# One pass over the router's query weights for five token tiles, three tiles chosen in it, an even spread over the dense dots

## Chip, cores, metric

One core of a Trainium2 chip runs the whole program. The metric is device time in microseconds (us) of one execution. Everything is float32.

## What is computed

The model has two layers. Each is a token mixer followed by a PEER expert mixer, and the change touches only the expert mixer, which runs twice (layer 0 and layer 1). 640 tokens (five tiles of 128; D = 1024) each choose 16 of 16384 single-neuron experts in each of 8 heads:

```python
def peer(h, w_q, subkeys, u_tab, v_tab):          # w_q 1024x2048, u_tab and v_tab 16384x1024
    q = (ht @ w_q).reshape(T, 8, 2, 128)
    s = jnp.einsum('thpd,hpnd->thpn', q, subkeys)
    s1, i1 = lax.top_k(s[:, :, 0], 16)
    s2, i2 = lax.top_k(s[:, :, 1], 16)
    cand = s1[..., :, None] + s2[..., None, :]     # 256 sums, a top 16 of them again
    sc, pos = lax.top_k(cand.reshape(T, 8, 256), 16)
    eidx = jnp.take_along_axis(i1 * 128 + i2, pos)
    gate = jax.nn.softmax(sc, axis=-1)
    a = gelu(einsum('td,tkd->tk', x, u_tab[eidx]))
    y = einsum('tk,tkd->td', gate * a, v_tab[eidx])
```

## The kernel before

`peer` treats the five token tiles in two ways. Tiles 0 and 1 (`GATHERED = 2`) are **gathered**: for each of their 256 picks (128 of each tile: 8 heads by 16) the pool queue (GpSimd) gathers one row of peer_u and one of peer_v for each of the 128 tokens, 0.524 MB a gather. DVE takes the dot product (`meet`) and adds the weighted row (`add_row`, 14 picks later, `LAG`). Tiles 2 to 4 are **dense**: all 16384 experts are computed for 384 tokens, and unchosen ones get a gate of zero. So the peer phase of a layer has three stages on TensorE (PE):

1. **Queries.** `project(c)` makes chunk c of 16 of the queries from w_q, `score(c)` multiplies it by the subkeys, one matmul a token tile. w_q is streamed twice: once for the two gathered tiles (256 columns a matmul), then again for the three dense tiles (384 columns). DVE chooses for tile 0 beside the first pass, and decodes it, and for tile 1 beside the second. A float32 matmul shows as two MATMUL records, each with its LDWEIGHTS.
2. **Dense dots.** 128 steps (`STEPS`). A step is `dots_of(i)`: 8 matmuls of 384 columns (16 records) on a block of peer_u that DVE has transposed (`turn(i)`, two buffers, so `turn(i + 2)` waits until `dots_of(i)` is done). ACT takes the gelu and stores the step's activations in HBM. In the same steps DVE makes the one-hot matrices of the dense tiles' choices (`one_hot`, 48 groups of 8 tokens), ACT scales them, PE multiplies them (`place_gates`, 16 records a group) and ACT stores the gates in HBM.
3. **Dense outputs.** 128 steps of 6 matmuls of 512 columns on peer_v (L1530), with weights that DVE multiplies from the reloaded activations and gates (`weigh`, L1748).

What sets the order around the change is a table written by hand, one entry a step i. In `before` the dots are cut into four stages of 32 steps: `head_at` says in which step DVE chooses which part of which head (tiles 2, 3, 4 in stages 0, 1, 2), `decode_at` puts a tile's `decode` in the first three steps of a stage, `groups_at` puts the 16 groups of a tile in the stage behind it, and `pace` says how many picks have been met by the end of step i. DVE runs in order: in loop i `turn(i + 2)`, then decode, one-hots, choosing, then `weigh`, meets and added rows.

`choose` is two parts a head (two top-16 of 128 scores; the top-16 of the 256 sums), `decode` three parts a tile (two big parts that look indices up, a small one that ends the softmax and, for a gathered tile, writes the indices the pool queue waits for). Choices of a tile are kept in a `Best` of 768 words; `best[0]` and `best[1]` are in h and mod_scale. The sync queue (SP) issues all loads in order: w_q quarters, peer_u blocks (three slots), then gates, activations and peer_v.

Of the kernel before, what the change touches and what calls it, by code (L numbers as in the profile page):

```python
# [16 lines left out]
ACT = mybir.ActivationFunctionType  # L17
# [1177 lines left out]
def query_slots(s, m):  # L1195
    return two_slots(m, s, (U_ROW_AT, U_ROW_AT + s.KD * 512)), \
        two_slots(m, s, (LATE_AT + s.KD * 512, LATE_AT)), \
        m.arena[:, KEYS_AT:KEYS_AT + 2 * s.HEADS * P].rearrange("p (c k) -> p c k", k=P)

def first_queries(s, m, a, l):

    slots, _, keys = query_slots(s, m)

    def early(sp):
        m.early.load(sp, 2, keys, a.peer_subkeys[l].rearrange("h s n k -> n (h s) k"))
        for i in range(2):
            for q in range(4):
                m.early.load(sp, 3 + i, slots[i][32 * q:32 * q + 32], quarter(a.peer_w_q[l], i, q))
    return early  # L1210

STAGE = 32
STEPS = 4 * STAGE
LAG = 14
FIRST_PICKS = 12

def groups_at(i):

    stage, r = divmod(i, STAGE)
    first, steps = 16 * (stage - 1), 20 if stage == 3 else 26
    if i < 0 or not 1 <= stage <= 3 or not 5 <= r < 5 + steps:
        return range(0)
    return range(first + 16 * (r - 5) // steps, first + 16 * (r - 4) // steps)

def head_at(i):

    stage, r = divmod(i, STAGE)  # L1230
    return (stage, (r - 4) // 3, (r - 4) % 3) if stage < 3 and 4 <= r < 28 and (r - 4) % 3 < 2 else None

def decode_at(i):

    stage, r = divmod(i, STAGE)
    return (stage - 1, r) if 1 <= stage <= 3 and r < 3 else None

def pace(i):  # L1240

    stage, r = divmod(i, STAGE)
    if i < 0:
        return FIRST_PICKS if i == -1 else 0
    if stage == 0:
        return 12 + 9 * (r + 1) // 8
    if stage in (1, 2):
        return 48 + 16 * (stage - 1) + (r + 1) // 2
    if stage == 3:
        return 80 + 9 * (r + 1) // 8  # L1250
    return 116 + 6 * (i - STEPS + 1) // 5

# [16 lines left out]
def peer(nc, s, m, a, l):  # L1269
# [19 lines left out]
    slots, late_slots, keys = query_slots(s, m)  # L1289
    keysT = m.shift[:].rearrange("p s (c n) -> p (s c) n", n=P)  # L1290
    spare = m.scale[:].rearrange("p b d -> p (b d)")
    q_cur = spare[:, 0:2 * ND].rearrange("p (b n) -> p b n", b=2)
# [9 lines left out]
    assert ACT_AT + ACT_SLOTS * ND <= ARENA and LATE_AT + 2 * KD * 512 <= ARENA  # L1302
# [31 lines left out]
    free.append(2 * ND)  # L1334
    best = [Best(take), Best(take_spare)]
# [22 lines left out]
    with phase(nc, f"q_full q_out s_full s_out keys_full keys_out w_landed*2 late_landed*2 u_landed*{U_SLOTS} u_ready dots_full "  # L1358
# [4 lines left out]
        def _(sp):  # L1363
# [9 lines left out]
            for n in range(2):  # L1373
                load_w(late_slots[n], n, S.late_landed[n])
# [3 lines left out]
            for n in range(2, LOADS):  # L1378
                sp.wait_ge(S.q_full, CHUNKS + 4 * (n - 1))
                load_w(late_slots[n % 2], n, S.late_landed[n % 2])  # L1380
            sp.wait_ge(S.q_full, CHUNKS + 12)
            for i in range(U_SLOTS):
                load_u(i)
# [64 lines left out]
        def _(pe):  # L1448
            def project(c, late):
                n, at = c // 4, c + CHUNKS * late  # L1450
                if late:
                    pe.wait_ge(S.late_landed[n % 2], 64 * (n // 2 + 1))
                elif n < 2:
                    m.early.wait(pe, 3 + n)
                else:
                    pe.wait_ge(S.w_landed[n % 2], 64)
                if at >= 2:
                    pe.wait_ge(S.q_out, at - 1)
                first, end = (N0, N) if late else (0, N0)
                w = late_slots[n % 2] if late else slots[n % 2]  # L1460
                for k in range(KD):
                    mm = pe.matmul(m.ps[:, c % 2, 0:end - first], w[:, k, c % 4 * P:(c % 4 + 1) * P],  # L1462
                                   m.hT[:, k, first:end], start=(k == 0), stop=(k == KD - 1))
                mm.then_inc(S.q_full, 1)

            def score(c, late):
                at = c + CHUNKS * late
                pe.wait_ge(S.q_out, at + 1)
                if at == 0:
                    pe.wait_ge(S.keys_out, 4)  # L1470
                if at >= 2:
                    pe.wait_ge(S.s_out, at - 1)
                for t in range(DENSE if late else GATHERED):
                    mm = pe.matmul(m.ps[:, 2 + c % 2, t * P:(t + 1) * P], q_cur[:, c % 2, t * P:(t + 1) * P], keysT[:, c],
                                   start=True, stop=True)
                mm.then_inc(S.s_full, 1)
# [32 lines left out]
            for at in range(2 * CHUNKS):  # L1509
                project(at % CHUNKS, at // CHUNKS)  # L1510
                if at >= 1:
                    score((at - 1) % CHUNKS, (at - 1) // CHUNKS)
            score(CHUNKS - 1, 1)
            pe.wait_ge(S.s_out, 2 * CHUNKS)
            for i in range(STEPS):
                dots_of(i)
                if decode_at(i - 2) is not None and decode_at(i - 2)[1] == 2:
                    turn_choice(decode_at(i - 2)[0])
                for n in groups_at(i - 2):
                    place_gates(n)  # L1520
# [15 lines left out]
        def _(act):  # L1536
            def query_out(c, late):
                at = c + CHUNKS * late
                act.wait_ge(S.q_full, at + 1)
                if at >= 2:  # L1540
                    act.wait_ge(S.s_full, at - 1)
                n = ND if late else N0
                nc.scalar.activation(q_cur[:, c % 2, 0:n], m.ps[:, c % 2, 0:n], ACT.Copy).then_inc(S.q_out, 1)

            def scores_out(c, late):
                act.wait_ge(S.s_full, c + CHUNKS * late + 1)
                t0, t1 = (GATHERED, T) if late else (0, GATHERED)
                src = m.ps[:, 2 + c % 2, 0:(t1 - t0) * P].rearrange("p (t n) -> p t n", n=P)
                nc.scalar.activation(scores[:, t0:t1, c // 2, c % 2], src, ACT.Copy).then_inc(S.s_out, 1)
# [55 lines left out]
            for at in range(2 * CHUNKS):  # L1605
                query_out(at % CHUNKS, at // CHUNKS)
                if at >= 1:
                    scores_out((at - 1) % CHUNKS, (at - 1) // CHUNKS)
                if at == CHUNKS + 4:
                    softmax(0)  # L1610
            scores_out(CHUNKS - 1, 1)
            softmax(1)
            for i in range(LAST):
                if i < STEPS:
                    for n in groups_at(i - 3):
                        gates_out(n)
                    gelu(i)
                    store_acts(i)
                    if decode_at(i) is not None and decode_at(i)[1] == 0:
                        softmax(GATHERED + decode_at(i)[0])  # L1620
                    if decode_at(i - 3) is not None and decode_at(i - 3)[1] == 2:
                        choice_out(decode_at(i - 3)[0])
                    for n in groups_at(i - 1):
                        apply_gate(n)
                for half in halves_by(i - 1):
                    activate(half)

        @block.vector
        def _(dve):
# [10 lines left out]
            def choose(t, h, b, part):  # L1640
# [3 lines left out]
                if part == 0:  # L1644
                    dve.wait_ge(S.s_out, CHUNKS * (t >= GATHERED) + 2 * h + 2)
                    for p in range(2):
                        best16(scores[:, t, h, p], rest[:, p], top[:, p], at[:, p])
                    return
# [59 lines left out]
            def turn(i):  # L1708
                dve.wait_ge(S.u_landed[i % U_SLOTS], 64 * (i // U_SLOTS + 1))
                if i >= 2:  # L1710
                    dve.wait_ge(S.dots_full, i - 1)
                else:
                    dve.wait_ge(S.q_full, 2 * CHUNKS)
# [35 lines left out]

            for h in range(H):  # L1750
                for part in range(2):
                    choose(0, h, best[0], part)
# [3 lines left out]
            for h in range(H):  # L1756
                for part in range(2):
                    choose(1, h, best[1], part)
                if h >= 2:
                    for p in range(2 * (h - 2), 2 * (h - 1)):  # L1760
                        meet(p)
            for part in range(3):
                decode(1, best[1], part)
                if part < 2:
                    turn(part)
            for i in range(LAST):
                if i + 2 < STEPS:
                    turn(i + 2)
                if i < STEPS:
                    if decode_at(i) is not None:  # L1770
                        t, part = decode_at(i)
                        decode(GATHERED + t, best[0], part)
                    for n in groups_at(i):
                        one_hot(n)
                    if head_at(i) is not None:
                        t, h, part = head_at(i)
                        choose(GATHERED + t, h, best[0], part)
# [529 lines left out]
```

## Time and profile before

| | |
|---|---|
| three runs | 4705.1 us median (4697.94 to 4714.69) |
| profiled execution | 4705.65 us, its span 4703.6 us |
| PE, DVE, ACT, POOL busy | 90%, 69%, 20%, 29% |
| queries, layer 0 and layer 1 | from 722 to 878 us, from 2962 to 3119 us |
| dense dots | from 895 to 1705 us, from 3136 to 3945 us |
| dense outputs | from 1718 to 2430 us, from 3960 to 4672 us |
| PE's mean granted clock | 0.947 of full speed |

A busy share is a mean over stages with different limits, so the views by stage and the idle time in front of PE's matmuls say more. "Idle before" is the time in which the engine stood still ahead of instructions of that group, with who released it. The two layers behave alike; the rows are mostly of layer 0. Times in a timeline are starts from the span's start; PE's records are pipelined, so the distance of two starts is what a matmul costs, not its own length.

### The profile page before, as it was taken

The page shows a single profiled execution, that of the slowest core. Times are in us where ns is not written, and L with a number is a line of the kernel's source. Part 1 is how long each engine was busy: PE and PEld are TensorE (multiplying, and loading weights), DVE is VectorE, ACT ScalarE, POOL GpSimd, SP SyncE. Part 2 cuts the span into 40 slices and gives each one's busy share as a digit, 9 for nine tenths or more (in the row PEclk, how much of TensorE's full clock was granted, in tenths as well). Part 3 has the DMA queues.
Part 4 walks back from the last instruction along what each step waited for, and adds up shares of the span by engine and source line. Part 5 has one row for each costly group of instructions (what it writes and reads, how often), then busy time and mean ns, then how long its engine had stood idle before and what let it go on. Part 6 is the DMA issues. An engine that isn't in the chain of part 4 may idle for free. (4 is left out here: it accounts for less than half of the span.)

```text
span 4703.6 us, 42696 instructions
## 1 busy us (share of the span) xinstructions
PE 4235.0 (90%) x14022; PEld 2378.3 (51%) x14022; DVE 3236.7 (69%) x5798; ACT 928.1 (20%) x2006; POOL 1367.3 (29%) x1267
## 2 busy tenths in 40 slices
PE   7997789898999989999979699988899998999997
PEld 2556747555656644444433344754566664444443
DVE  3885746898888866556550554689888886656555
ACT  1112212102534520000010242210244442000000
POOL 0003600242111435445410331023211134445442
PEclk9998889999999999999989599999999999999998
DMA  6650035799988999999960003479998899999995
GB/s 206 206 179 24 4 106 108 208 302 265 256 221 240 335 368 392 384 382 388 384 241 24 21 1 85 96 205 306 265 256 218 250 313 368 392 381 392 383 390 218
DMA packets 590541, 1147.79 MB, mean 244 GB/s; under 512 B 52025, under 2 KB 366521, under 8 KB 584047
## 3 DMA queue, kind: packets, MB, share of 16 engines
q1 hardware_dynamic: 383416, 493.73, 35.4%
q0 software_dynamic: 147456, 536.94, 32.7%
q10 hardware_dynamic: 59448, 114.40, 6.9%
q8 instruction: 113, 1.85, 0.2%
q14 instruction: 108, 0.88, 0.1%
HBM read 1040.74 MB, written 104.14 MB: 243 GB/s over the span
## 5 line engine op out<-in xcount | busy, mean ns | idle before, releaser
L1483 PE MATMUL ps<-hT,arena 128*128 128x384 f32 x4096 | 1376.9, 495 | 118.9 <-DVE arena L1714 118.6
L1483 PEld LDWEIGHTS ps<-hT,arena 128*128 128x128 f32 x4096 | 780.1, 193 | 663.1 <-DVE arena L1714 112.3
L1423 POOL DMA_INDIRECT arena<-in_peer_v,small x512 | 550.8, 1076 | 1443.8 <-DVE mod_shift L1741 1353.9
L1419 POOL DMA_INDIRECT arena<-in_peer_u,small x512 | 593.6, 1159 | 780.4 <-DVE tail L1723 452.0
L1530 PE MATMUL ps<-arena 128*128 128x512 f32 x1536 | 696.2, 615 | 97.9 <-DMA arena<-in_peer_v 97.9
L1530 PE MATMUL ps<-arena,mod_scale 128*128 128x512 f32 x1536 | 664.4, 592 | 0.0
L1741 DVE SCALAR_TENSOR_TENSOR mod_shift<-arena,tail,mod_shift 128x1024 f32<-128x1024 f32 x508 | 651.5, 1282 | 13.9 <-DMA arena<-in_peer_v,small 1.7
L1723 DVE CUSTOM_DVE_ANT_0 arena<-arena,h 128x1024 f32<-128x1024 f32 x512 | 616.6, 1213 | 16.3 <-DMA arena<-in_peer_u,small 13.2
L1530 PEld LDWEIGHTS ps<-arena 128*128 128x128 f32 x1536 | 301.2, 198 | 491.2 <-issue 490.2
L1530 PEld LDWEIGHTS ps<-arena,mod_scale 128*128 128x128 f32 x1536 | 291.8, 190 | 367.4 <-issue 367.4
L1748 DVE TENSOR_TENSOR arena<-arena 128x384 f32<-128x384 f32 x128 | 71.2, 556 | 544.4 <-DMA arena<-act_rows 544.4
L1714 DVE STREAM_TRANSPOSE arena<-arena 128x1024 f32<-128x1024 f32 x256 | 317.7, 1241 | 167.1 <-PE ps L1483 110.5
L1559 ACT ACTIVATE arena<-ps 128x384 f32<-128x384 f32 x256 | 125.8, 491 | 969.3 <-PE ps L1483 968.8
L1462 PE MATMUL ps<-hT,arena 128*128 128x256 f32 (+1 forms) x1024 | 287.2, 434 | 0.1
L1599 ACT ACTIVATE tail<-tail 128x8 f32<-128x8 f32 x64 | 13.3, 207 | 1345.1 <-DVE tail L1723 1340.6
L1578 ACT ACTIVATE arena<-arena,h 128x128 f32<-128x128 f32 x768 | 234.9, 388 | 48.0 <-ACT arena L1559 35.1
L1462 PEld LDWEIGHTS ps<-hT,arena 128*128 128x128 f32 x1024 | 190.7, 191 | 71.7 <-DMA arena<-in_peer_w_q 0.3
L578 PE MATMUL ps<-hT,arena 128*128 128x512 f32 x384 | 199.4, 601 | 2.2 <-PEq L70 2.2
L1500 PEld LDWEIGHTS ps<-arena,mod_scale 128*128 128x128 f32 x1536 | 186.3, 192 | 26.3 <-issue 1.7
L786 POOL TENSOR_TENSOR arena<-arena 128x320 f32<-128x320 f32 x56 | 65.1, 1162 | 456.8 <-POOLq L70 405.0
L1588 ACT ACTIVATE arena<-ps 128x512 f32<-128x512 f32 x192 | 185.4, 1062 | 17.3 <-PE ps L1500 17.3
L1500 PE MATMUL ps<-arena,mod_scale 128*128 128x128 f32 x1536 | 187.1, 275 | 0.2 <-ACT arena L1588 0.2
(279 smaller groups left out, 3996.7 us busy)
## 6 DMA issues: line engine op xcount, KB each, us to landing
arena<-in_peer_u SPq DMA_DIRECT2D x1024, 128.0 KB, 5.6
arena<-in_peer_v SPq DMA_DIRECT2D x128, 1024.0 KB, 12.4
act_rows<-arena ACTq DMA_DIRECT2D x256, 192.0 KB, 5.3
gate_rows<-arena ACTq DMA_DIRECT2D x48, 1024.0 KB, 8.0
arena<-gate_rows SPq DMA_DIRECT2D x32, 1536.0 KB, 40.6
arena<-in_w_mod SPq DMA_DIRECT2D x72, 512.0 KB, 3.8
arena<-in_peer_w_q SPq DMA_DIRECT2D x64, 512.0 KB, 11.7
arena<-act_rows SPq DMA_DIRECT2D x32, 768.0 KB, 20.0
```

The source lines that it names most:

```text
L578: pe.matmul(m.ps[:, b, :], lhsT, m.hT[:, k, 0:512], start=first, stop=end)
L1419: pool.indirect_dma_start(u_rows[:, p % U_ROWS], None, u_table, at).then_inc(m.u_landed[p % U_ROWS], 16)
L1423: pool.indirect_dma_start(v_rows[:, p % V_ROWS], None, v_table, at).then_inc(m.v_landed[p % V_ROWS], 16)
L1462: mm = pe.matmul(m.ps[:, c % 2, 0:end - first], w[:, k, c % 4 * P:(c % 4 + 1) * P], m.hT[:, k, first:end], start=(k == 0), stop=(k == KD - 1))
L1483: mm = pe.matmul(m.ps[:, i % 4, 0:ND], u_turned[:, i % 2, k], m.hT[:, k, N0:N], start=(k == 0), stop=(k == KD - 1))
L1500: mm = pe.matmul(m.ps[:, 6 + half, c * P:(c + 1) * P], hot_j[:, n % 2, tok], hot_i[:, n % 2, tok], start=True, stop=True)
L1530: mm = pe.matmul(m.ps[:, o, :], w_in[k // ABLOCK % 2][:, k % ABLOCK, t * P:(t + 1) * P], v_in[v % V_SLOTS][:, k % VBLOCK, half * 512:(half ...
L1578: e = nc.scalar.activation(one, one, ACT.Copy, scale=chosen[:, 2, at:at + 1])
L1588: nc.scalar.activation(gates[:, g % 2, :, at:at + 4].rearrange("p i t -> p t i"), m.ps[:, 6 + half, :].rearrange("p (t i) -> p t i", t=4), ...
L1714: dve.transpose(u_turned[:, i % 2].rearrange("p c (m a) -> p m c a", m=4), u_raw[:, i % U_SLOTS].rearrange("p m (c b) -> p m c b", b=32)). ...
L1723: dve.tensor_tensor_reduce(row, row, m.h[:, p // P], 1.0, 0.0, ALU.mult, ALU.add, dots[:, half % 2, j:j + 1]).then_inc(S.dotted, 1)
L1741: dve.scalar_tensor_tensor(y, row, by, y, ALU.mult, ALU.add).then_inc(S.dve_added, 1)
```

## The change

- One pass over w_q for all five tiles: each of the 128 weight blocks of `project` is used for a matmul of 512 columns and one of 128; `score(c)` has five tile matmuls; ACT copies 640 columns instead of 256 or 384. The second stream of w_q, its slots and its semaphore are gone.
- The first three peer_u blocks are loaded at once, ahead of w_q blocks 2 and 3 on SP, and DVE turns the first two before it begins to choose.
- In the pass DVE chooses for tiles 0, 1 and 2, head by head (a third `Best`, in words that the one-hots use later), then decodes tile 0. Tile 1 is decoded in steps 0 to 2 of the dots, tile 2 in 3 to 5, tile 3 in 40 to 42, tile 4 in 80 to 82. Tiles 3 and 4 are chosen in steps 8 to 38 and 46 to 76, a part every second step. The 16 groups of a tile take 29 steps, from steps 10, 47 and 87.
- `pace`: no picks are met before the dots (there were 12) or in their first six steps, then 0.9 a step, up to 110 at the end of the dots (there were 116), then 1.25 a step (there were 1.2).

```diff
@@ the tables (head_at, decode_at and groups_at follow these constants)
-STAGE = 32
-STEPS = 4 * STAGE
+STEPS = 128
 LAG = 14
-FIRST_PICKS = 12
+DECODE_FROM = {1: 0, 2: 3, 3: 40, 4: 80}
+PLACE_FROM, PLACE_STEPS = {2: 10, 3: 47, 4: 87}, 29
+CHOOSE_FROM = {3: 8, 4: 46}
...
 def pace(i):
 
-    stage, r = divmod(i, STAGE)
-    if i < 0:
-        return FIRST_PICKS if i == -1 else 0
-    if stage == 0:
-        return 12 + 9 * (r + 1) // 8
-    if stage in (1, 2):
-        return 48 + 16 * (stage - 1) + (r + 1) // 2
-    if stage == 3:
-        return 80 + 9 * (r + 1) // 8
-    return 116 + 6 * (i - STEPS + 1) // 5
+    if i < STEPS:
+        return max(0, 9 * (i - 4) // 10)
+    return 110 + 5 * (i - STEPS + 1) // 4
@@ SP
-            for n in range(2):
-                load_w(late_slots[n], n, S.late_landed[n])
+            for i in range(U_SLOTS):
+                load_u(i)
             for n in range(2, LOADS):
                 sp.wait_ge(S.q_full, 4 * (n - 1))
                 load_w(slots[n % 2], n, S.w_landed[n % 2])
-            for n in range(2, LOADS):
-                sp.wait_ge(S.q_full, CHUNKS + 4 * (n - 1))
-                load_w(late_slots[n % 2], n, S.late_landed[n % 2])
-            sp.wait_ge(S.q_full, CHUNKS + 12)
-            for i in range(U_SLOTS):
-                load_u(i)
@@ PE, project(c) and score(c)
                 for k in range(KD):
-                    mm = pe.matmul(m.ps[:, c % 2, 0:end - first], w[:, k, c % 4 * P:(c % 4 + 1) * P],
-                                   m.hT[:, k, first:end], start=(k == 0), stop=(k == KD - 1))
+                    lhsT = w[:, k, c % 4 * P:(c % 4 + 1) * P]
+                    pe.matmul(m.ps[:, b, :], lhsT, m.hT[:, k, 0:512], start=(k == 0), stop=(k == KD - 1))
+                    mm = pe.matmul(m.ps[:, b + 1, 0:N - 512], lhsT, m.hT[:, k, 512:N], start=(k == 0),
+                                   stop=(k == KD - 1))
...
-                for t in range(DENSE if late else GATHERED):
+                for t in range(T):
@@ DVE, ahead of the loop over the steps
+            for i in range(2):
+                turn(i)
             for h in range(H):
-                for part in range(2):
-                    choose(0, h, best[0], part)
+                for t in range(GATHERED + 1):
+                    for part in range(2):
+                        choose(t, h, best[t], part)
             dve.wait_ge(S.iota_made, 2)
             for part in range(3):
                 decode(0, best[0], part)
-            for h in range(H):
-                for part in range(2):
-                    choose(1, h, best[1], part)
-                if h >= 2:
-                    for p in range(2 * (h - 2), 2 * (h - 1)):
-                        meet(p)
-            for part in range(3):
-                decode(1, best[1], part)
-                if part < 2:
-                    turn(part)
```

## Rows read from the trace of the kernel before

**Rows 1.** Groups of layer 0's dots; behind | idle before them, releaser
```profile
L1483 PE MATMUL ps<-hT,arena 128*128 128x384 f32 x2048 | 689.7, 495 | 59.4 <-DVE arena L1714 59.4
...
L1714 DVE STREAM_TRANSPOSE arena<-arena 128x1024 f32<-128x1024 f32 x128 | 158.8, 1241 | 83.9 <-PE ps L1483 59.4 <-DMA arena<-in_peer_u 24.2 <-DVE small L1692 0.2
```

**Rows 2.** The same view, layer 1's dots
```profile
L1483 PE MATMUL ps<-hT,arena 128*128 128x384 f32 x2048 | 687.2, 494 | 59.5 <-DVE arena L1714 59.2
```

**Rows 3.** The same view, layer 0's dense outputs
```profile
L1530 PE MATMUL ps<-arena 128*128 128x512 f32 x768 | 348.0, 615 | 48.0 <-DMA arena<-in_peer_v 48.0
```

**Rows 4.** Stretches: length; PE, PEld, DVE, ACT, POOL busy (count); clock, DMA share, GB/s
```profile
783.00:878.00 95.00, 95.00 (x364) 60.73 (x362) 85.30 (x277) 17.93 (x36) 24.59 (x22) 1.00 0.64 175
895.00:1087.00 192.00, 176.18 (x515) 100.08 (x516) 170.52 (x350) 16.73 (x37) 69.62 (x64) 0.96 0.96 283
1750.00:2200.00 450.00, 422.52 (x954) 184.84 (x954) 267.39 (x380) 2.51 (x12) 220.76 (x191) 0.97 1.03 386
```

**Rows 5.** Timeline of PE, layer 0's queries and first dots: start, length
```profile
722.00 2.32 PE L1462 MATMUL ps<-hT,arena 128*128 128x256 f32 x10
...
835.53 0.83 PE L1474 MATMUL ps<-mod_shift,mod_scale 128*128 128x128 f32 x6
836.20 5.33 PE L1462 MATMUL ps<-hT,arena 128*128 128x384 f32 x16
841.36 0.83 PE L1474 MATMUL ps<-mod_shift,mod_scale 128*128 128x128 f32 x6
...
876.34 1.68 PE L1474 MATMUL ps<-mod_shift,mod_scale 128*128 128x128 f32 x12
894.93 7.52 PE L1483 MATMUL ps<-hT,arena 128*128 128x384 f32 x16 [16.91 <-DVE arena L1714]
904.08 46.71 PE L1483 MATMUL ps<-hT,arena 128*128 128x384 f32 x144 [1.63 <-DVE arena L1714]
```

**Rows 6.** Timeline of PE in an earlier phase, matmuls of 512 and 128 columns in turn
```profile
204.96 1.02 PE L578 MATMUL ps<-hT,arena 128*128 128x512 f32 x2
...
206.04 1.02 PE L578 MATMUL ps<-hT,arena 128*128 128x512 f32 x2
```

**Rows 7.** Timeline of DVE, decoding tile 0, then head 0 and 1 of tile 1
```profile
796.90 0.29 DVE L1662 TENSOR_TENSOR h<-h 128x128 f32<-128x128 f32 x1
...
806.40 0.96 DVE L1675 TENSOR_TENSOR h<-h,iota 128x768 f32<-128x768 f32 x1
...
816.88 0.29 DVE L1634 MAX8 mod_scale<-arena 128x8 f32<-128x128 f32 x1
...
823.53 0.29 DVE L1634 MAX8 mod_scale<-arena 128x8 f32<-128x128 f32 x1
```

**Rows 8.** Timeline of DVE inside a step: meet, turn, one-hots, added row, turn
```profile
1138.29 1.23 DVE L1723 CUSTOM_DVE_ANT_0 arena<-arena,h 128x1024 f32<-128x1024 f32 x1
1139.44 0.08 DVE L1723 DVE_READ_ACCUMULATOR2_ANT tail<- 128x1 f32 x1
...
1140.61 1.18 DVE L1703 TENSOR_TENSOR mod_scale<-h 128x1024 f32<-128x1024 f32 x1
...
1142.96 1.28 DVE L1741 SCALAR_TENSOR_TENSOR mod_shift<-arena,tail,mod_shift 128x1024 f32<-128x1024 f32 x1
1144.16 1.24 DVE L1714 STREAM_TRANSPOSE arena<-arena 128x1024 f32<-128x1024 f32 x1
```

**Rows 9.** Groups at the first decode in the dots, 1100 to 1200 us
```profile
L1483 PE MATMUL ps<-hT,arena 128*128 128x384 f32 x238 | 81.2, 500 | 10.2 <-DVE arena L1714 10.2
```

**Rows 10.** Groups of the turns in the dots' stage 0, 1000 to 1100 us
```profile
L1714 DVE STREAM_TRANSPOSE arena<-arena 128x1024 f32<-128x1024 f32 x16 | 19.8, 1241 | 12.6 <-DMA arena<-in_peer_u 12.6
```

**Rows 11.** DMA queues from 1520 to 1700 us: packets, MB, share of 16 engines
```profile
q0 software_dynamic: 8704, 31.67, 52.1%
q1 hardware_dynamic: 15389, 13.85, 29.5%
q10 hardware_dynamic: 4951, 13.59, 19.6%
```

## What the change will do to the time

> **What bounds the kernel now.** I read the groups by stage first, for the idle time in front of PE's matmuls. In the dots PE stands still for 59.4 us of layer 0 and 59.5 us of layer 1, always for DVE's turn (L1714) [rows 1, 2]. In the dense outputs it stands still for 48.0 us of a layer for peer_v [rows 3]. The stretches then say what those stages are: from 1750 to 2200 us the DMA engines are full (share 1.03, 386 GB/s), so the outputs go at the pace of the bytes; in the queries PE has no gap and its clock is at the upper level, while DVE is busy for 85.3 of 95 us [rows 4]. The timelines give the single prices. So the bound is PE in the queries, PE with DVE close behind it in the dots (whichever is later at each turn), and DMA in the outputs. I compute layer 0 and double it.
>
> **Queries, PE.** Before: from 722.0 to 876.34 + 1.68 = 878.0, 156.0 us [rows 5]. After, a pair of matmuls with 512 and 128 columns starts 206.04 - 204.96 = 1.08 us after the last (two records of each, other weights every time) [rows 6]; a chunk has 8 pairs, 8.66 us. Its scores are 10 records; 6 take 836.20 - 835.53 = 0.67 us [rows 5], so 1.11 us. 16 x 9.77 = 156.4 us. The columns streamed are the same, and dropping the second stream of w_q frees DMA while nobody waits for it: **+0.6 us** with rounding, a gain of nothing.
>
> **Start of the dots.** Before, PE waits 16.91 us after the queries, then starts `dots_of(0)` at 894.93 [rows 5]. After, turns 0 and 1 are long done, so `dots_of(0)` and `(1)` follow at once; each costs 16 x 46.71/144 = 5.19 us [rows 5], which brings PE to 878.6 + about 1 for the last score copy + 10.4 = 890.0. `turn(2)` stands behind all the choosing on DVE. One head of one tile costs 823.53 - 816.88 = 6.65 us [rows 7], three tiles 19.95 us, while PE brings a head's scores every 2 x 9.77 = 19.5 us. The first head's scores are there after three chunks and two scores, 722 + 26.0 + 2.2 + 1 = 751; DVE is a little slower than PE from then on and ends at 751 + 8 x 19.95 = 911. `decode(0)` takes 816.88 - 796.90 = 20.0 us [rows 7] and the turn 1140.61 - 1139.44 = 1.16 us [rows 8]: `dots_of(2)` can start at 932. PE idles **42.0 us** where it idled 16.9, with two steps in hand. The cover of 20 us of `decode(0)` and of tile 2's choosing is gone because they now lie between the last score and a turn.
>
> **The dots, step by step.** PE: a step 5.19 us; a group of one-hots 16 records of 0.67/6 = 0.11 us, 1.78 us [rows 5]; 16 groups 28.4 us. DVE, from one start to the next [rows 8]: turn 1.16, meet 1.15, added row 1.20, a pair of one-hots 1142.96 - 1140.61 = 2.35 us; so a bare step costs 1.16 + 0.9 x 2.35 = 3.28 us. A part of choosing is 6.65/2 = 3.33 us, the decoding parts 9.5, 8.1 and 1.6 [rows 7]. With two turn buffers DVE can run ahead by at most 5.19 - 1.16 = 4.0 us. In order:
> - Steps 0 to 5, two decodes: from the start of `dots_of(2)` to that of `dots_of(7)` DVE has 9.5 + 8.1 + 1.6 + 9.5 + 8.1 and 5 turns, 42.6 us, PE 5 steps, 26.0: idle **16.6**.
> - Steps 6 to 9: DVE 16.8, PE 20.8, DVE gains 4.0 of slack.
> - Steps 10 to 38: DVE 29 x 3.28 + 15 x 3.33 + 16 x 2.35 = 182.6, PE 29 x 5.19 + 28.4 = 178.9: slack 0.3. Step 39 gives 1.9.
> - Steps 40 to 46, a decode and one part: 45.8 against 36.3: idle **7.3**.
> - Steps 47 to 75: 179.3 against 178.9, idle **0.4**; 76 to 79 bring the slack to 4.0.
> - Steps 80 to 86: 42.2 against 36.3, idle **1.9**. From 87 on PE is the slower one.
> The same sum for a decode before, two heavy loops of 9.5 + 8.1 against slack, is seen as 10.2 us idle [rows 9]. So the even spread does remove waits: past the first decodes 9.6 us are left of the 42.5 that stood behind the start. But 16.6 for the two decodes in a row is new.
>
> **Waits of the turns for peer_u.** Before, they come where DMA is full: 12.6 us in 100 us of stage 0 [rows 10], 24.2 in the layer [rows 1]. After, a step with gates moves 1.8 x 0.524 = 0.94 MB of gathers, 0.524 of peer_u and 0.49 of activations and gates. At the prices of a full stretch (share x 180 us / MB: 2.96, 3.83 and 2.60 us a MB for the queues q0, q1, q10 [rows 11]) that is 2.8 + 2.0 + 1.3 = 6.1 us in a step of 6.2: nearly full, and DVE has no slack there to hide a late block. Bounds: 0 (as if DMA kept up) and 24 (as in the layer before); I take **8**, nearer to the lower end because stage 0 asks for 1.125 picks a step of 5.2 us and this for 0.9 of 6.2.
>
> Idle of PE in the queries' end and the dots: 42.0 + 16.6 + 9.6 + 8 = 76.2 against 59.4, +16.8; with the query terms of 0.6 and 1.0, **+18.4 us a layer**. What the clock costs on top I leave as it is: before, the dots take 1705 - 895 = 810 us for 128 x 5.19 + 48 x 1.78 = 750 of work and 42.5 of idle time, the other 18 going with stretches at the lower clock level (16 records in 7.52 us behind the long wait [rows 5], 0.96 granted in stage 0 [rows 4]). The long wait is followed by one such restart in both kernels.
>
> **Dense outputs.** By the end of the dots 110 picks are met, not 116, and 96 rows added, not 102. These 12 gathers, 6.29 MB, move into the stage that is at the DMA limit: 954/12 = 79.5 steps in 450 us are 5.66 us a step where PE needs 12 records of 0.43 [rows 4]. 6.29 MB at 386 GB/s are **+16.3 us a layer**. Bounds: 0 (they fit in gaps) and 20 (with the clock). I take 16.3: in the row share and bandwidth are flat for 450 us, so bytes set the pace.
>
> **Sum.** 18.4 + 16.3 = 34.7 us a layer, 69.4 in two: 4705.65 + 69.4 = **4775 us**, 1.5% more than the profiled execution, which is 0.5 us over the median of the three.
>
> **Rivals.**
> 1. The outputs take the 12 gathers for free: late gathers wait among themselves and peer_v isn't delayed. For it: PE's waits are only 48.0 us, and DVE has room there. Against: the flat 386 GB/s. Then +18.4 x 2: 4742. The trace can't tell it, since both queues are always filled there. Chance 0.17.
> 2. Faster: the lower clock level in the dots is due to many short waits, and an even load ends it. The place is steps 10 to 127, the price the 18 us a layer above. It decides only if DVE keeps its slack through steps 40 and 80, so that the 9.6 and the 8 us go as well: 35.6 a layer against 34.7 of loss is a draw, 4704; with rival 1's free gathers besides, 4671. Middle 4690. Against it: steps 10 to 38 and 47 to 75 leave DVE under 1 us of slack by the sum. Chance 0.13.
> 3. Worse: DVE waits for peer_u throughout. At stage 0's rate, 12.6 us in 32 steps, over the 80 steps in which DVE has no slack, it is 31 instead of 8: +46 in two layers, 4821. For it: 6.1 of 6.2 us above. Chance 0.12.
> The rest, **0.58**, is the forecast, by its own terms 4750 to 4800.
>
> "The same" is within 0.3%, 14 us, about what a measurement here can tell. Slower by more: the forecast, rivals 1 and 3 and nothing of 2, less a little: 0.82. Same: half of rival 2, 0.07. Faster 0.11. The range of eight in ten: rival 1 with 0 us of waits for peer_u is 4726, rival 3 is 4821 plus the clock's share: 4722 to 4828.
>
> **What would show it.** PE's group L1483 should show about 75 us of idle time in front of it in a layer, of which one gap of about 42 us some 11 us behind the queries, then four gaps of 3 to 5 us. Queries still take 156 us, and the score-to-choice waits of DVE all but vanish after 751. L1530 should wait about 64 us instead of 48 for peer_v, the stretch still at 385 GB/s, with 5.77 us a step. I am wrong if the gap at the start is under 30 us (then DVE had finished earlier than 911), if DVE's turns wait for peer_u over 25 us a layer, or if the outputs take no longer than 712 us.

## The result and the profile after

The changed kernel takes 4738.18 us (4734.09 to 4740.6) against 4701.52 us (4691.49 to 4714.69) for the one before, six runs each: a ratio of 1.0074, 95% interval 1.0059 to 1.0088. It is slower, as forecast, but by 37 us where 69 were forecast. The time lies in the range given; the size was off by nearly a factor of two. The ratios go by fast executions alone; one execution of the kernel called spread below took 9946.3 us, which counts in its median of 4674.87 us and not in its ratio.

The profiled execution took 4740.6 us, its span is 4738.2 us. By stage, from a layer's first query matmul, the two traces give (starts of the first and last matmuls of each stage, us):

| | before, layer 0 / 1 | after, layer 0 / 1 | forecast of the change |
|---|---|---|---|
| queries to the end of the dots | 982.9 / 982.7 | 994.2 / 999.4 | +18.4 |
| from there to the first output matmul | 13.5 / 15.8 | 7.6 / 7.5 | none |
| dense outputs | 711.3 / 711.2 | 721.5 / 722.8 | +16.3 |
| sum | 1707.7 / 1709.7 | 1723.3 / 1729.7 | +34.7 |

So a layer costs 15.6 and 20.0 us more, not 34.7.

The start of the dots, in the timeline of PE after the change (start, length, then the idle time in front and who ended it), beside [rows 5]:

```profile
877.63 2.40 PE L1472 MATMUL ps<-mod_shift,mod_scale 128*128 128x128 f32 x20
880.82 10.59 PE L1481 MATMUL ps<-hT,arena 128*128 128x384 f32 x32 [0.79 <-ACT arena L1547]
932.79 8.14 PE L1481 MATMUL ps<-hT,arena 128*128 128x384 f32 x16 [41.38 <-DVE arena L1708]
943.49 5.43 PE L1481 MATMUL ps<-hT,arena 128*128 128x384 f32 x16 [2.56 <-DVE arena L1708]
952.75 18.83 PE L1481 MATMUL ps<-hT,arena 128*128 128x384 f32 x48 [3.83 <-DVE arena L1708]
975.39 7.12 PE L1481 MATMUL ps<-hT,arena 128*128 128x384 f32 x16 [3.81 <-DVE arena L1708]
```

The two steps in hand run at 880.82, then PE stands still for 41.38 us until turn 2. The next breaks are the two decodings in a row, and at 975.39 `dots_of(7)` starts: 42.6 us after `dots_of(2)`, the forecast figure (42.6 in layer 1 too, 3230.34 - 3187.70). The groups of the dots of both layers (busy, mean ns | idle before) answer [rows 1, 2]:

```profile
L1481 PE MATMUL ps<-hT,arena 128*128 128x384 f32 x2048 | 687.7, 496 | 70.9 <-DVE arena L1708 70.0 <-ACT arena L1547 0.8
...
L1708 DVE STREAM_TRANSPOSE arena<-arena 128x1024 f32<-128x1024 f32 x126 | 156.4, 1241 | 98.8 <-PE ps L1481 84.2 <-DMA arena<-in_peer_u 13.7 <-DVE small L1688 0.4
```

```profile
L1481 PE MATMUL ps<-hT,arena 128*128 128x384 f32 x2048 | 688.6, 496 | 73.8 <-DVE arena L1708 72.9 <-ACT arena L1547 0.8
```

PE's idle time in the dots rose from 59 to 71 and 74 us. The same view up to 1000 us, and then for the middle of the dots (1000 to 1460 us), where DVE was to be as late as PE, gives

```profile
L1481 PE MATMUL ps<-hT,arena 128*128 128x384 f32 x182 | 67.7, 535 | 52.4 <-DVE arena L1708 51.6 <-ACT arena L1547 0.8
...
L1481 PE MATMUL ps<-hT,arena 128*128 128x384 f32 x1163 | 388.7, 493 | 14.8 <-DVE arena L1708 14.8
...
L1708 DVE STREAM_TRANSPOSE arena<-arena 128x1024 f32<-128x1024 f32 x72 | 89.2, 1239 | 23.1 <-PE ps L1481 19.4 <-DMA arena<-in_peer_u 3.6
```

52.4 us of idle time up to there and 14.8 in the middle, with only 3.6 us in which a turn waited for peer_u. The outputs answer [rows 3]:

```profile
L1528 PE MATMUL ps<-arena 128*128 128x512 f32 x768 | 348.9, 616 | 51.1 <-DMA arena<-in_peer_v 51.1
```

The idle time counts the gap ahead of the stage too, 13.1 us of the 48.0 before and 7.1 of the 51.1 after. Inside the stage PE's waits for peer_v rose from 34.9 to 44.0 us, which is nearly all of the stage's 10 us.

### The profile page after: what moved, and what is told of

Its sections match the earlier page's. It is cut to its first block and busy times, and to the rows that moved or that the text cites. A ratio compares the mean times of both kernels' runs of the same rounds, so it can differ in the third digit from the quotient of the medians.

```text
span 4738.2 us, 42480 instructions
## 1 busy us (share of the span) xinstructions
PE 4238.3 (89%) x14022; PEld 2344.3 (49%) x14022; DVE 3236.2 (68%) x5798; ACT 925.0 (20%) x1946; POOL 1360.0 (29%) x1267
## 5 line engine op out<-in xcount | busy, mean ns | idle before, releaser
L1481 PEld LDWEIGHTS ps<-hT,arena 128*128 128x128 f32 x4096 | 783.7, 194 | 685.2 <-DVE arena L1708 158.3
L1423 POOL DMA_INDIRECT arena<-in_peer_v,small x512 | 534.5, 1044 | 1355.7 <-DVE mod_shift L1735 1247.5
L1460 PE MATMUL ps<-hT,arena 128*128 128x512 f32 x512 | 263.0, 595 | 0.0
L578 PE MATMUL ps<-hT,arena 128*128 128x512 f32 x384 | 199.4, 601 | 2.2 <-PEq L70 2.2
L268 DVE SCALAR_TENSOR_TENSOR mod_scale<-arena,silu_c,mod_scale 128x512 f32<-128x512 f32 x252 | 168.7, 744 | 2.4 <-DMA arena<-in_w_mod 2.4
```

The source lines that it names most:

```text
L578: pe.matmul(m.ps[:, b, :], lhsT, m.hT[:, k, 0:512], start=first, stop=end)
L1423: pool.indirect_dma_start(v_rows[:, p % V_ROWS], None, v_table, at).then_inc(m.v_landed[p % V_ROWS], 16)
L1460: pe.matmul(m.ps[:, b, :], lhsT, m.hT[:, k, 0:512], start=(k == 0), stop=(k == KD - 1))
L1481: mm = pe.matmul(m.ps[:, i % 4, 0:ND], u_turned[:, i % 2, k], m.hT[:, k, N0:N], start=(k == 0), stop=(k == KD - 1))
```

## The experiments

Ratios are to the kernel before, run on the same chip. The unchanged change is 1.0074.

**Gathers moved across the boundary.** Both kernels edit the last stretch of `pace` only:

```diff
-    if i < STEPS:
-        return max(0, 9 * (i - 4) // 10)
-    return 110 + 5 * (i - STEPS + 1) // 4
+    if i < 87:
+        return max(0, 9 * (i - 4) // 10)
+    if i < STEPS:
+        return 74 + 42 * (i - 87) // 40            # end104: 74 + 30 * (i - 87) // 40
+    return 116 + 6 * (i - STEPS + 1) // 5          # end104: 104 + 13 * (i - STEPS + 1) // 10
```

> The changed kernel with one edit in its pace: from step 87 on, where DVE has slack, the picks rise to 116 at the end of the dots, as before the change, and then by 1.2 a step. 12 gathers a layer (6.29 MB) go back from the outputs to the dots. Theory A (the outputs' time is their bytes, as predicted): 16.3 us a layer less, 4738 - 33 = 4705, with the outputs of a layer at 712 us. Theory B (the traces: outputs 11 us longer after the change, but the gap at their start 7 us shorter, because DMA carries less at the end of the dots): the two come back together, 4 us a layer, 4730, with a gap of 13 us instead of 7 in front of the outputs. Theory C (gathers are free there): 4738, outputs still 722 us.

> The changed kernel with one edit in its pace, the other way: from step 87 on the picks rise to 104 only, then by 1.3 a step. 12 more gathers a layer move into the outputs. Theory A (bytes): 16.3 us a layer more, 4738 + 33 = 4771. Theory B (partly taken back by a shorter gap): the gap has 7 us left to lose and may lose 2 to 4 of them, outputs +11: 4738 + 16 = 4754. Theory C (free): 4738.

Measured: 4725.04 us, 1.0054 (1.0037 to 1.0071), and 4751.18 us, 1.0101 (1.0084 to 1.0119). The two differ by 24 gathers a layer and 26.1 us, so 12 gathers are worth 6.5 us a layer; against the change itself the ratios give 9 us less and 13 us more. That is Theory B, between its 4 us a layer for end116 and its 8 for end104, and well under half of Theory A's 16.3. The lines of layer 0 are the first output matmul with the gap in front of it and the DMA traffic of the stage: first the kernel before, then the change, then end116, then end104.

```profile
1718.45 22.51 PE L1530 MATMUL ps<-arena 128*128 128x512 f32 x48 [13.08 <-DMA arena<-in_peer_v]
...
DMA packets 121284, 265.14 MB, mean 372 GB/s; under 512 B 6368, under 2 KB 68320, under 8 KB 121260
```

```profile
1725.28 23.28 PE L1528 MATMUL ps<-arena 128*128 128x512 f32 x48 [7.12 <-DMA arena<-in_peer_v]
...
DMA packets 122581, 269.86 MB, mean 374 GB/s; under 512 B 6512, under 2 KB 68464, under 8 KB 122558
```

```profile
1734.37 5.82 PE L1530 MATMUL ps<-arena 128*128 128x512 f32 x8 [10.44 <-DMA arena<-in_peer_v]
...
DMA packets 121215, 264.95 MB, mean 374 GB/s; under 512 B 6361, under 2 KB 68287, under 8 KB 121192
```

```profile
1719.46 10.92 PE L1530 MATMUL ps<-arena 128*128 128x512 f32 x21 [2.07 <-DMA arena<-in_peer_v]
...
DMA packets 124654, 277.11 MB, mean 377 GB/s; under 512 B 6736, under 2 KB 68816, under 8 KB 124631
```

The gap shrinks with the load at the end of the dots: 13.08, 7.12, 10.44 and 2.07 us for 116, 110, 116 and 104 picks. The stage itself takes 711, 722, 708 and 734 us for 265.1, 269.9, 265.0 and 277.1 MB, 372 to 377 GB/s over the stage in all four. So the outputs do follow their bytes, but 24 gathers (12.6 MB) between end116 and end104 cost them 25.8 us, not 33; 8.4 of these come back in the gap, and 4.3 in the queries and dots, which take 998.2 us with 116 picks and 993.9 with 104. There the turns wait 25.6 us for peer_u with 116 picks and 3.1 us with 104. In layer 1 the same three parts are 19.8, 8.0 and -1.5 us, so the sum is again 13 us for 24 gathers, split otherwise.

**Tile 2 not chosen in the pass.**

```diff
-                for t in range(GATHERED + 1):
+                for t in range(GATHERED):
                     for part in range(2):
                         choose(t, h, best[t], part)
...
-                        decode(t, best[t] if t < 3 else best[0], part)
+                        decode(t, best[t] if t < 2 else best[0], part)
```

> The changed kernel without the choosing of tile 2 in the pass: it is left out, so tile 2's choices are wrong, and its decoding reads tile 0's old words. It tells what tile 2's choosing costs where it stands. Theory: DVE then keeps up with the scores and has only head 7 of two tiles (13.3 us) behind the last score; decoding tile 0 and turn(2) end at 915 instead of 932 in the time of layer 0, the gap falls from 41 to about 24 us and nothing later changes: 17 to 18 us a layer, 4738 - 35 = 4703, no slower than the kernel before. Rival (the dots are bound further on, by DVE's sum or DMA, so a late start is made good): gap 24 but under 10 us less in all, 4730. Rival (DVE isn't late because of its sum but waits for scores): gap still over 35, 4738.

Measured: 4709.88 us, 1.0019 (1.0007 to 1.003), 0.55% or 26 us less than the change. PE's start and the group of layer 0's dots:

```profile
880.81 10.59 PE L1481 MATMUL ps<-hT,arena 128*128 128x384 f32 x32 [0.79 <-ACT arena L1547]
917.16 7.42 PE L1481 MATMUL ps<-hT,arena 128*128 128x384 f32 x16 [25.76 <-DVE arena L1708]
...
L1481 PE MATMUL ps<-hT,arena 128*128 128x384 f32 x2048 | 691.2, 497 | 56.8 <-DVE arena L1708 55.9 <-ACT arena L1547 0.8
```

The gap is 25.76 us where 24 were expected, and 26 of the expected 35 us arrive. The rival that a late start is made good would have given under 10; the rival of waits for scores is out. The choosing of tile 2, put ahead of the turn that PE waits for, costs 13 us a layer. This kernel leaves that work out altogether, so 13 us is the price of having it there against not having it; moving it would cost something elsewhere.

**The single pass alone**, with the old tables.

```diff
             for h in range(H):
-                for t in range(GATHERED + 1):
+                for t in range(GATHERED):
                     for part in range(2):
                         choose(t, h, best[t], part)
             dve.wait_ge(S.iota_made, 2)
-            for part in range(3):
-                decode(0, best[0], part)
+            for t in range(GATHERED):
+                for part in range(3):
+                    decode(t, best[t], part)
...
+    if stage == 0:
+        return 9 * (r + 1) // 8
+    if stage in (1, 2):
+        return 36 + 22 * (stage - 1) + 11 * (r + 1) // 16
+    if stage == 3:
+        return 80 + 9 * (r + 1) // 8
+    return 116 + 6 * (i - STEPS + 1) // 5
```

> Half of the change alone: one pass over the query weights for five tiles, in which DVE chooses for tiles 0 and 1 only and then decodes both; one-hots, choosing and decoding of the dense tiles stay in the four stages of the kernel before; picks 36, 58, 80 and 116 at the ends of the stages. Theory: two decodings of 20 us and 13 us of choosing stand behind the last score, so the gap is 882 + 13 + 40 + 1 - 891 = 45 us where it was 17, and the dots lose at the three decodings as before; the kernel is then 4720 to 4735, slower than before by the single pass alone, and the new tables aren't what costs. Rival (the single pass is harmless and the new tables with two decodings in a row and tile 2 in the pass cost the time): 4705.

Measured: 4737.15 us, 1.0085 (1.0068 to 1.0102), just above the 4720 to 4735 expected.

```profile
879.42 10.59 PE L1478 MATMUL ps<-hT,arena 128*128 128x384 f32 x32 [0.79 <-ACT arena L1544]
934.95 25.48 PE L1478 MATMUL ps<-hT,arena 128*128 128x384 f32 x70 [44.94 <-DVE arena L1706]
...
L1478 PE MATMUL ps<-hT,arena 128*128 128x384 f32 x2048 | 686.5, 494 | 78.7 <-DVE arena L1706 77.7 <-ACT arena L1544 0.8
```

The gap is 44.94 us, as worked out. The whole loss is there without any of the new tables: the pass costs it, because two passes let DVE decode tile 0 beside the second one, and one pass puts every decoding behind the last score. The new tables move time more than they cost it: from the first query matmul to the end of the dots pass_only takes 8.7 and 6.4 us a layer longer than the change, and from there to the end of the outputs, with 116 picks met in the dots and not 110, 4.2 and 5.8 us less.

**Tile 0 decoded in the steps.**

```diff
-            for part in range(3):
-                decode(0, best[0], part)
...
-DECODE_FROM = {1: 0, 2: 3, 3: 40, 4: 80}
-PLACE_FROM, PLACE_STEPS = {2: 10, 3: 47, 4: 87}, 29
-CHOOSE_FROM = {3: 8, 4: 46}
+DECODE_AT = {0: (0, 1, 2), 1: (3, 4, 5), 2: (6, 7, 8), 3: (43, 44, 45), 4: (83, 84, 85)}
+PLACE_FROM, PLACE_STEPS = {2: 13, 3: 50, 4: 90}, 29
+CHOOSE_FROM = {3: 11, 4: 49}
```

> The changed kernel with tile 0's decoding taken from ahead of the loop into steps 0 to 2 of the dots, and tile 1's, tile 2's and all other entries of DVE's table three steps later; lumps still stand next to each other. DVE's order of work is the same but for three turns brought forward. Theory (what counts is how many turns stand ahead of DVE's work after the last score): PE has three steps more done when DVE has finished the same work, 3 x 5.2 = 15.6 us a layer, and the later part isn't longer: 4738 - 31 = 4707; gap at the start about 22 us. If only spacing heavy parts helps (theory of the spread kernel's last 33 us): the same 4707, since the spread kernel was at 4675. Rival (DVE's sum or DMA makes up for it): 4738.

Measured: 4718.75 us, 1.0047 (1.0031 to 1.0063), by the ratios 13 us less than the change; in the traces the layers are 9.9 and 14.9 us shorter.

```profile
913.51 7.48 PE L1482 MATMUL ps<-hT,arena 128*128 128x384 f32 x16 [22.24 <-DVE arena L1708]
...
L1482 PE MATMUL ps<-hT,arena 128*128 128x384 f32 x2048 | 692.7, 498 | 57.5 <-DVE arena L1708 56.7 <-ACT arena L1548 0.8
```

The gap is 22.24 us, as expected, but by the medians less than half of the 31 us arrive, 6 to 7 us a layer. The traced execution is the fastest of its six (4707.02 us), so the 9.9 and 14.9 us of the traces are more than the kernel gives as a rule. Single executions can't be compared to 10 us: the stretch between the two layers' peer phases, the same work in every kernel, took from 520 to 533 us in the traces. The gap that is gone is partly waited for again at the lumps behind it: in layer 0 it fell by 19.1 us and the idle time of the whole dots by 13.4.

**The same work, spread.** In addition, head 7 of tiles 1 and 2 moves into steps 0 and 1, and a light step stands between two heavy ones.

```diff
+LATE = {0: (1, 7), 1: (2, 7)}
+DECODE_AT = {0: (2, 4, 6), 1: (7, 9, 11), 2: (12, 14, 16), 3: (50, 52, 54), 4: (86, 88, 90)}
+PLACE_FROM, PLACE_STEPS = {2: 21, 3: 59, 4: 95}, 28
+CHOOSE_FROM = {3: 18, 4: 54}
...
+        return max(0, 14 * (i - 10) // 15)
+    return 109 + 5 * (i - STEPS + 1) // 4
...
             for h in range(H):
                 for t in range(GATHERED + 1):
                     for part in range(2):
-                        choose(t, h, best[t], part)
+                        if (t, h) not in LATE.values():
+                            choose(t, h, best[t], part)
...
+                    if i in LATE:
+                        t, h = LATE[i]
+                        for part in range(2):
+                            choose(t, h, best[t], part)
```

> The changed kernel with the same work in another order on DVE: head 7 of tiles 1 and 2 is chosen in steps 0 and 1 of the dots, tile 0 is decoded in steps 2, 4 and 6, tile 1 in 7, 9 and 11, tile 2 in 12, 14 and 16, tiles 3 and 4 in 50, 52, 54 and 86, 88, 90, so that a light step stands between two heavy parts; one-hots from steps 21, 59 and 95 over 28 steps, tiles 3 and 4 chosen from 18 and 54, picks from step 11 up to 109. Theory (the idle time of PE comes of where DVE's lumps stand, not of their sum): the gap at the start falls from 41 to about 9 us, three of 3 to 6 follow, and the later decodes cost 4 to 7 each, some 40 us idle a layer instead of 72: 4738 - 64 = 4674, 0.6% under the kernel before; down to 4660 if the clock also stays up longer. Rival (DVE's sum sets the end of the dots, and moving its parts moves nothing): the gap is small but waits come later, 4738 within 10.

Measured: 4674.87 us, 0.9938 (0.9921 to 0.9956): the time expected, and faster than both kernels.

```profile
880.65 10.59 PE L1482 MATMUL ps<-hT,arena 128*128 128x384 f32 x32 [0.79 <-ACT arena L1548]
900.21 7.29 PE L1482 MATMUL ps<-hT,arena 128*128 128x384 f32 x16 [8.97 <-DVE arena L1708]
907.99 5.43 PE L1482 MATMUL ps<-hT,arena 128*128 128x384 f32 x16 [0.49 <-DVE arena L1708]
915.77 5.43 PE L1482 MATMUL ps<-hT,arena 128*128 128x384 f32 x16 [2.35 <-DVE arena L1708]
926.40 28.48 PE L1482 MATMUL ps<-hT,arena 128*128 128x384 f32 x80 [5.20 <-DVE arena L1708]
...
L1482 PE MATMUL ps<-hT,arena 128*128 128x384 f32 x2048 | 683.1, 493 | 35.0 <-DVE arena L1708 34.0 <-ACT arena L1548 0.8
...
L1708 DVE STREAM_TRANSPOSE arena<-arena 128x1024 f32<-128x1024 f32 x126 | 156.2, 1241 | 74.5 <-PE ps L1482 53.9 <-DMA arena<-in_peer_u 20.2
```

The gap is 8.97 us and the following ones 0.5, 2.4 and 5.2 (expected 9 and three of 3 to 6); the idle time in front of the dots' own matmuls is 35.0 us. Here PE also stands still in front of the gates' matmuls, for ACT, where the change had 0.4 us:

```profile
L1499 PE MATMUL ps<-arena,mod_scale 128*128 128x128 f32 x768 | 97.2, 282 | 7.1 <-ACT arena L1587 3.8 <-ACT arena L1577 3.3
```

Together that is 42.1 us (expected some 40, and 71.3 in the change). DVE does the same work but for one pick, in another order. What PE waits for is decided by where a turn stands in DVE's queue. Of the 64 us between the two kernels decode0_in had 13; how the rest divides between head 7 of two tiles, moved behind turns 2 and 3, and the light steps put between heavy ones was not measured.

**More gathers into the spread kernel's dots.**

```diff
-    if i < STEPS:
+    if i < 92:
         return max(0, 14 * (i - 10) // 15)
-    return 109 + 5 * (i - STEPS + 1) // 4
+    if i < STEPS:
+        return 76 + 5 * (i - 91) // 4              # spread115: 76 + 13 * (i - 91) // 12
+    return 121 + 8 * (i - STEPS + 1) // 7          # spread115: 115 + 6 * (i - STEPS + 1) // 5
```

> The spread kernel with one edit in its pace: from step 92 on 1.25 picks a step, 121 at the end of the dots instead of 109, then 8/7 a step. 24 gathers a layer go back into the dots. Theory (6.5 us a layer for 12 gathers, as the two kernels with 104 and 116 show): 26 us less, 4649, 1.1% under the kernel before. Rival (DMA is full at the end of the dots, so the turns wait for peer_u and the gap in front of the outputs grows by what the outputs gain): 4675, with turns that wait for peer_u over 40 us a layer.

> The spread kernel with picks up to 115 at the end of the dots (from step 92 on 13/12 a step), then 1.2 a step; 109 and 121 were 4675 and 4667 against 4705 and 4697 before. Theory (moving gathers back and forth is worth nothing once DMA is full at the end of the dots: outputs 13 us a layer shorter for 12 gathers, dots and the gap behind them longer by almost as much): 0.6% under the kernel before, 4670. Rival (DMA has some room in the dots, and 115 is still inside it, 6.5 us a layer): 4657.

Measured: 4666.55 us, 0.9941 (0.9925 to 0.9957), and 4672.06 us, 0.9935 (0.9918 to 0.9951). Neither differs from the spread kernel. For spread121, layer 0:

```profile
L1484 PE MATMUL ps<-hT,arena 128*128 128x384 f32 x2048 | 690.5, 496 | 43.0 <-DVE arena L1710 41.9 <-ACT arena L1550 0.8
...
L1710 DVE STREAM_TRANSPOSE arena<-arena 128x1024 f32<-128x1024 f32 x126 | 156.0, 1240 | 67.9 <-DMA arena<-in_peer_u 45.2 <-PE ps L1484 22.2
...
1720.56 4.66 PE L1531 MATMUL ps<-arena 128*128 128x512 f32 x6 [14.47 <-DMA arena<-in_peer_v]
...
DMA packets 119821, 259.80 MB, mean 373 GB/s; under 512 B 6208, under 2 KB 68160, under 8 KB 119798
```

The outputs fall from 722.9 to 696.4 us, but turns now wait 45.2 us for peer_u instead of 20.2, the way from the queries to the end of the dots is 17 us longer, and the gap ahead of the outputs grows by 6 us, to 14.47. Of the 17 us, 8 are idle time in front of the dots' matmuls (43.0 instead of 35.0) and 2 in front of the gates' (8.9 instead of 7.1); the other 7, in which PE has its records but takes longer over them, no run explains. The 24 gathers move the time across the boundary and bring next to nothing (4 us in layer 0, nothing in layer 1). In spread115 the turns' waits are already there:

```profile
L1710 DVE STREAM_TRANSPOSE arena<-arena 128x1024 f32<-128x1024 f32 x126 | 156.0, 1240 | 68.5 <-DMA arena<-in_peer_u 42.7 <-PE ps L1484 25.4
```

**A decoding moved in the kernel with two passes.**

```diff
-            for part in range(3):
-                decode(1, best[1], part)
-                if part < 2:
-                    turn(part)
+            for i in range(2):
+                turn(i)
...
                 if i < STEPS:
+                    if i in (0, 2, 3):
+                        decode(1, best[1], (0, 2, 3).index(i))
```

> The kernel before the change with one edit: the first two turns stand right behind the choosing of tile 1, and tile 1 is decoded in steps 0, 2 and 3 of the dots, not ahead of them. The gap at the start falls from 17 to about 6 us. Theory: DVE has no free moment from there to the end of stage 0 (172 us of table work and 19 of decoding against 166 of PE), so its sum sets when stage 0 ends and the turns brought forward are waited for later: 4697 to 4703, as before. It is the single pass, which takes 53 us of tile 2's choosing out of the dots, that leaves DVE room for the spread kernel's gain. Rival (moving a decoding into the steps is worth its gap in any kernel, 10 us a layer): 4680.

Measured: 4696.06 us, 0.9987 (0.9975 to 0.9998), 6 us less than before: between the theory's nothing and the rival's 20, nearer to the theory, and within what counts as the same.

```profile
878.22 1.68 PE L1474 MATMUL ps<-mod_shift,mod_scale 128*128 128x128 f32 x12
887.14 17.56 PE L1483 MATMUL ps<-hT,arena 128*128 128x384 f32 x48 [7.24 <-DVE arena L1714]
907.56 12.28 PE L1483 MATMUL ps<-hT,arena 128*128 128x384 f32 x32 [2.86 <-DVE arena L1714]
...
L1483 PE MATMUL ps<-hT,arena 128*128 128x384 f32 x296 | 103.1, 509 | 17.4 <-DVE arena L1714 17.4
```

The gap falls from 16.91 to 7.24 us, but of the 17.4 us of idle time up to 1000 us (23.0 before) 10 lie behind it, and the layer's idle time in the dots is 53.8 us where it was 59.4. Through stage 0, up to 1087 us, PE goes on waiting for turns (26.9 us in all, 32.7 before) while turns wait only 6.4 us for PE: DVE is the later engine there for most of the time, as expected.

## Why the prediction came out as it did

- **Queries, +0.6 us: right.** The scores of the last chunk start 154.1 us behind the first matmul, and take 2.4; the pass costs PE what two did.
- **Start, 42.0 us of gap: right** (41.4 in both layers), with DVE's chain as the cause: it falls without tile 2's choosing (25.8), with tile 0's decoding moved into the steps (22.2), and with that decoding and head 7 of tiles 1 and 2 moved (9.0).
- **Two decodings in a row: right.** 42.6 us from `dots_of(2)` to `dots_of(7)`. Only 10 of the 16.6 us show as idle time, since PE's matmuls between the breaks run partly at the lower clock level and fill part of it: the 16 records at 932.79 took 8.14 us and the 48 at 952.75 took 18.83 (granted clock 0.58 from 952.75 to 960.0, 1.00 from there), 3 us each over 5.2 a step. I had added idle times and left the clock's cost as a constant beside them; part of it was counted twice.
- **Later decodings and turns waiting for peer_u, 9.6 + 8 us: the sum right by luck, the split wrong.** Behind 1000 us PE idles 70.9 - 52.4 = 18.5 us in layer 0 (52.4 being the idle time up to there). But a turn waited for peer_u for only 3.6 us where DVE had no slack; the waits for peer_u came later, where they cost little, and DVE's lumps cost the rest. I took 8 between 0 and 24; the bound of 0 was the nearer one.
- In all, queries and dots rose by 11.3 and 16.7 us, not 18.4, chiefly because of that double counting.
- **Dense outputs, 16.3 us: the step that failed.** The stage is bound by its bytes, as said, but it rose by 10.2 and 11.6 us, and the sum lacked the other end of the move: DMA was full at the end of the dots too, so taking 12 gathers out of there let the first peer_v blocks land earlier (up to 1718 us, the end of layer 0's dots, two of their 1 MB loads had been issued in the change, and none in the kernel before up to its end at 1705), and the gap ahead of the outputs fell by 6 and 8 us. Netted, the move of 12 gathers costs 10.2 - 5.9 = 4.3 and 11.6 - 8.3 = 3.3 us in the two layers and 6.5 in the two experiments, not 16.3. I had the row for it, queues whose shares add up to 101% from 1520 to 1700 us [rows 11], and used it for prices only. What makes 12 gathers 10 to 13 us in the stage and not 16.3 is only partly clear. Part of the 6.29 MB isn't in the stage at all: its traffic rose by 269.86 - 265.14 = 4.72 MB, the rest presumably having landed before it began, and 4.72 MB at 386 GB/s are 12 us. The stage's last 100 us, in which DMA has room (share under 1), look the same in both, first before and then after:

```profile
2330.00:2430.00 100.00, 100.00 (x234) 44.02 (x232) 51.67 (x62) 0.21 (x1) 27.23 (x23) 1.00 0.77 282
```

```profile
2347.00:2447.00 100.00, 98.35 (x230) 43.25 (x228) 52.56 (x64) 0.42 (x2) 27.37 (x23) 1.00 0.77 280
```

What is left here is 1 to 2 us. Between end116 and end104 it is 6: 277.11 - 264.95 = 12.16 MB more took 25.8 us where 386 GB/s give 31.5, the mean rate of the stage rising from 374 to 377 GB/s. Why it rises with the number of gathers I haven't tried; it stays open.
- **Rival 1 (gathers free in the outputs): wrong in mechanism**, since the stage's length follows its bytes in five kernels, though its 4742 was near the result.
- **Rival 2 (the clock comes back with an even load): wrong for these kernels.** Beyond work (156.5 + 749.8 us) and idle time, that in front of the gates' matmuls included, layer 0 has 983.4 - 156.0 - 749.8 - 59.4 = 18.2 us before from the first query matmul to the end of the last of the dots, 994.7 - 156.5 - 749.8 - 71.3 = 17.1 after, and 964.7 - 156.5 - 749.8 - 42.1 = 16.3 in the spread kernel, with 42 us of idle time instead of 71. The 18 us that were to come back are nearly all still there, and from `dots_of(2)` to the end of the dots the granted clock is 0.98 in the change and in the spread kernel.
- **Rival 3 (turns wait for peer_u everywhere): not in this kernel**, though such waits come back in spread121. Its price was read wrongly: the 12.6 us of [rows 10] are of 100 us that reach past stage 0, which ends at 1087 us. Stage 0 itself, 32 steps, has 6.0:

```profile
L1714 DVE STREAM_TRANSPOSE arena<-arena 128x1024 f32<-128x1024 f32 x32 | 39.7, 1240 | 15.6 <-PE ps L1483 9.3 <-DMA arena<-in_peer_u 6.0 <-DVE small L1692 0.2
```

At that rate 80 steps are 15 us, not 31, and the rival's total would have been 4789, inside the forecast's own 4750 to 4800.

## What to carry over

When work moves from one stage to the next and the shared resource is full on both sides of the boundary, price both sides; only the difference counts. When an engine feeds another in order, ask for each lump how many of the items the other engine waits for stand behind it, and put those first: the same DVE work, with turns brought forward and light steps between heavy ones, turned 0.7% of loss into 0.6% of gain. It needs an engine with room to catch up: with two passes the same kind of move gave 0.1%.

## What was not expected of the hardware

A stall costs more than its length, but part of that lies inside the next stall: behind 41 us of idle time 16 matmul records of 384 columns took 8.14 us instead of 5.2, and the break that followed was shorter for it. The stretches around them, in layer 0 of the change (granted clock third from the end) show PE at the lower level, 1.2 GHz, at first and at the upper one, 2.4 GHz, a step later:

```profile
932.80:937.00 4.20, 4.20 (x7) 2.38 (x8) 3.99 (x8) 2.08 (x3) 3.29 (x4) 0.50 0.69 212
937.00:941.00 4.00, 3.93 (x10) 1.92 (x9) 3.83 (x6) 0.03 (x1) 3.09 (x4) 0.84 1.05 348
943.50:949.00 5.50, 5.42 (x16) 2.95 (x16) 5.33 (x6) 0.04 (x1) 3.66 (x4) 1.00 1.03 387
```

So PE's idle time alone understates a late producer, and idle time plus a fixed cost for the clock overstates it; the distance between two steps' starts (42.6 us forecast, and measured in both layers) is the figure to forecast.
